# Re-ordering the softmax and weight-split work of the last attention stage of a fused two-block transformer kernel

## The edit

In the fox stage every engine's split of slot s + 2 moves to the head of slot s, on ScalarE and VectorE alike; before, it came inside or behind the two softmax steps. VectorE's `qk_norm` in slots 3 and 4 moves from behind both steps to between them. The two roots of slot 2, which shared one logarithm and one exponential table load, become two calls of `qk_roots`, and TensorE's sums for them come at its steps 3 and 5 instead of 2 and 3. For the two memory units VectorE writes scaled logits to SBUF and takes the maximum there, and ScalarE reads them from there; before, both read PSUM. In the feed-forward layer ahead, ScalarE copies the log sums (`fln`) out behind the split of its down slot 3, not ahead of it and of `qk_roots`. In the output stage one upper and one lower split move ahead of the last unit's work, and one lower split into the fox stage.

```diff
--- before.py
+++ after.py
@@ -1143,7 +1143,7 @@
                         hooks = {1: lambda: scores(i), 2: lambda: values(i - 2), 3: third,
                                  5: lambda: scores(i + 1), 6: lambda: values(i - 1)}
                         if s == 2:
-                            hooks = {2: third, 3: lambda: qk_norm(sq[:, 6:8, :])}
+                            hooks = {3: third, 5: lambda: qk_norm(sq[:, 6:8, :])}
                         narrow_slot(n.g + s, n.e + s, s, h, hooks)
                         if s > 2:
                             turned(i)
@@ -1404,11 +1404,7 @@
                         load_log()
                         fn(fz[:, 1, :], fz[:, 1, :], ACT.Ln, bias=one[:, 0:1]).then_inc(fz_log, 1)
                         rows_out(fv[:, :, 4 * P:6 * P], ps[:, 6, :].rearrange("p (t n) -> p t n", t=TT))
-                        rows_out(fln[:, :, :].rearrange("p t n -> p (t n)"), ps[:, 6, 0:SEQ], scale=-1.0 / SCALE)
                         qk_roots()
-                        n.use(5)
-                        for hh in range(12):
-                            n.use(4 + hh % 4)
                     n.g += FT
                     n.e += FT
                     n.c += FT
@@ -1418,6 +1414,11 @@
                     for s in range(FT // 2):
                         if s:
                             split(n.g + s + AHEAD, n.g + s + AHEAD)
+                        if arg[0] == 6 and s == 1:
+                            rows_out(fln[:, :, :].rearrange("p t n -> p (t n)"), ps[:, 6, 0:SEQ], scale=-1.0 / SCALE)
+                            n.use(5)
+                            for hh in range(12):
+                                n.use(4 + hh % 4)
                         if s in (5, 10):
                             pair = (s // 5 * 2 - 2, s // 5 * 2 - 1)
                             if arg[1] is not None:
@@ -1490,8 +1491,8 @@
                     if arg[0] == 3:
                         turned(7)
                         upper_out(6)
+                        split(n.g + 3, n.g + 3)
                         upper_out(7)
-                        split(n.g + 3, n.g + 3)
                     for s in range(4):
                         if arg[0] < 3:
                             if s == 0:
@@ -1615,22 +1616,18 @@
 
                         if not 0 <= u < len(FOX_UNITS):
                             return
+                        mem = FOX_UNITS[u][0] == "mem"
                         for c in range(2):
                             n.use(4 + c)
-                            if FOX_UNITS[u][0] == "mem":
+                            if mem:
                                 act_e.wait_ge(l_ready, s0 + 2 * u + c + 1)
-                                for a in range(TT):
-                                    last = fn(Lf[:, u % 2, c, a, :], ps[:, 4 + c, a * SEQ:(a + 1) * SEQ], ACT.Exp, scale=SCALE,
-                                              bias=negm[:, u % 2, c, a:a + 1], accum_out=ssum[:, u % 2, c, a:a + 1])
-                                last.then_inc(drained[4 + c], 1)
                             else:
                                 act_e.wait_ge(drained[4 + c], n.fill[4 + c])
-                                for a in range(TT):
-                                    m = P if a else SEQ
-                                    last = fn(Lf[:, u % 2, c, a, 0:m], Lf[:, u % 2, c, a, 0:m], ACT.Exp, scale=-1.0,
-                                              bias=negm[:, u % 2, c, a:a + 1], accum_out=ssum[:, u % 2, c, a:a + 1])
-                                if c:
-                                    last.then_inc(p_exp, 1)
+                            for a in range(TT):
+                                m = P if a and not mem else SEQ
+                                last = fn(Lf[:, u % 2, c, a, 0:m], Lf[:, u % 2, c, a, 0:m], ACT.Exp, bias=negm[:, u % 2, c, a:a + 1],
+                                          scale=1.0 if mem else -1.0, accum_out=ssum[:, u % 2, c, a:a + 1])
+                        last.then_inc(p_exp, 1)
 
                     def turned(u):
 
@@ -1659,35 +1656,26 @@
                         upper_out(i - 2)
 
                     for s in range(7):
+                        split(n.g + s + AHEAD, n.g + s + AHEAD)
                         if s == 0:
-                            split(n.g + 2, n.g + 2)
                             mean_log()
                             mean_root()
                             qk_squares(fqm[:, :, :], (summed, n.e + 1), free=1)
                         elif s == 1:
                             qk_squares(fq[:, 0:2, :], (summed, n.e + 2), sq[:, 6:8, :], 1)
-                            split(n.g + 3, n.g + 3)
                         elif s == 2:
-                            load_log()
-                            for d, b in ((qn, 3), (sq[:, 6:8, :], 7)):
-                                act_e.wait_ge(filled[b], n.use(b))
-                                fn(d[:, :, :].rearrange("p a n -> p (a n)"), ps[:, b, :], ACT.Ln, bias=epsc[:, 0:1],
-                                   scale=1.0 / HD).then_inc(drained[b], 1)
-                            for d, b in ((qn, 3), (sq[:, 6:8, :], 7)):
-                                act_e.wait_ge(drained[b], n.fill[b])
-                                fn(d[:, :, :], d[:, :, :], ACT.Exp, scale=-0.5).then_inc(qn_rs, 1)
-                            split(n.g + 4, n.g + 4)
+                            qk_roots(qn, 3)
+                            qk_roots(sq[:, 6:8, :])
                             qk_squares(fq[:, 2:4, :], (summed, n.e + 3), free=1)
                         else:
                             step(2 * s - 6)
                             if s < 5:
                                 qk_roots((qn, sq[:, 6:8, :])[s - 3], 3)
-                            if s == 6:
-                                split(n.g + 8, n.g + 8)
                             step(2 * s - 5)
-                            split(n.g + (9 if s == 6 else s + 2), n.g + (9 if s == 6 else s + 2))
                         if s == 3:
                             qk_squares(fq[:, 4:6, :], (summed, n.e + 4), sq[:, 6:8, :], 1)
+                        if s == 6:
+                            split(n.g + 9, n.g + 9)
                         if s >= 4:
                             act_e.wait_ge(summed, n.e + s + 1)
                             t = accT[:, s % 2]
@@ -2346,9 +2333,10 @@
                                 for b2, f2 in zip((6, 7), turned_fill[u - 2]):
                                     dve.wait_ge(filled[b2], f2)
                             if what == "mem":
-                                m = negm[:, u % 2, c, :]
-                                link(v.tensor_reduce(m, ps[:, b, :].rearrange("p (a n) -> p a n", a=TT), AX_X, ALU.max, negate=True))
-                                v.tensor_scalar(m, m, SCALE, None, ALU.mult).then_inc(l_ready, 1)
+                                v.tensor_scalar(Lf[:, u % 2, c].rearrange("p a n -> p (a n)"), ps[:, b, :], SCALE, None, ALU.mult)\
+                                    .then_inc(drained[b], 1)
+                                dve.wait_ge(drained[b], n.fill[b])
+                                v.tensor_reduce(negm[:, u % 2, c, :], Lf[:, u % 2, c], AX_X, ALU.max, negate=True).then_inc(l_ready, 1)
                                 continue
 
 
@@ -2363,11 +2351,7 @@
 
                         if not 0 <= u < len(FOX_UNITS):
                             return
-                        if FOX_UNITS[u][0] == "mem":
-                            for b in (4, 5):
-                                dve.wait_ge(drained[b], n.fill[b])
-                        else:
-                            dve.wait_ge(p_exp, u0 + u - 1)
+                        dve.wait_ge(p_exp, u0 + u + 1)
                         r = rinv[:, u % 2]
                         link(v.reciprocal(r, ssum[:, u % 2]))
                         for c in range(2):
@@ -2406,34 +2390,31 @@
                         dve.wait_ge(z_post, p0 + p + 1)
                         v.tensor_scalar(fg[:, 2 * p:2 * p + 2, :], accT[:, p % 2], 0.5, 0.5, ALU.mult, ALU.add).then_inc(gate_done, 1)
 
-                    def step(i, g=None):
+                    def step(i):
                         lower_part(i - 3)
                         logits(i)
-                        if g is not None:
-                            split(g, g)
                         gated(i - 2)
                         scaled(i)
 
                     for s in range(7):
-                        if s == 0:
-                            split(n.g + 2, n.g + 2)
+                        split(n.g + s + AHEAD, n.g + s + AHEAD)
                         if s == 2:
                             qk_norm(fqm[:, :, :], gain(1, R_MQ + 1), qn, 3)
                             qk_norm(fq[:, 0:2, :], gain(1, R_FQ), sq[:, 6:8, :])
                         if s >= 3:
                             if s >= 5:
                                 gates_of(s - 5)
-                            step(2 * s - 6, n.g + s + 1)
```

(7 more changed lines are left out.)

## The program it belongs to

```python
# last layer of the second block
q = rms_norm_2(split_heads(proj[..., :MAIN_WIDTH], FOX_HEADS), fox_q_gain[j])     # 12 heads of 64
gate = proj[..., MAIN_WIDTH:2 * MAIN_WIDTH]
qm_raw = proj[..., 2 * MAIN_WIDTH:]
o = forgetting_attention(q, k_sh, v_sh, cum_log_f)     # causal, logits + D_t - D_s, softmax over s <= t
main = merge_heads(o) * jax.nn.sigmoid(gate)
...
mem_o = memory_attention(qm_raw, mem_n, w_mem_kv[l], mem_q_gain[l], mem_k_gain[l])  # 4 heads, 256 memory tokens
mixed = jnp.concatenate([main.astype(x.dtype), mem_o.astype(x.dtype)], axis=-1)
x = x + mixed @ w_out[l]
x = x + 0.5 * swiglu_2(rms_norm_2(x, ffn2_norm[l]), ffn2_w_gate[l], ffn2_w_up[l], ffn2_w_down[l])
```

## The kernel as it stood

| what | before |
|---|---|
| time, median of 3 (lowest to highest) | 2414.14 us (2414.01 to 2417.35) |
| the profiled execution: its own time, its span | 2417.35 us, 2415.5 us |
| TensorE busy | 2342.4 us (97%) |
| VectorE busy | 1734.9 us (72%) |
| ScalarE busy | 1385.0 us (57%) |
| mean granted clock of TensorE | 0.990 |
| fox stage, 2150 to 2160 us: ScalarE, VectorE, TensorE busy of 10 us | 9.71, 7.72, 10.00 |
| the same, 2160 to 2170 us | 9.94, 7.82, 10.00 |
| the same, 2170 to 2180 us (granted clock 0.83) | 7.25, 7.79, 8.21 |
| one table load of ScalarE (L1171, L1234) in the fox stage | 1.28 us |

### Its profile

How to read it: one execution, slowest core, us unless ns; L and a number is a source line. 1 busy time by engine, 2 the same in 40 slices (tenths; PEclk the granted TensorE clock), 3 DMA queues, 4 the chain that set the end, 5 groups by cost and what they waited for, 6 DMA issues and landing times.

```text
span 2415.5 us, 35991 instructions
## 1 busy us (share of the span) xinstructions
PE 2342.4 (97%) x14116; PEld 2025.2 (84%) x14116; DVE 1734.9 (72%) x2012; ACT 1385.0 (57%) x1678; POOL 70.7 (3%) x101
## 2 busy tenths in 40 slices
PE   7999999999999999999999999798999999999998
PEld 6888877888888888788888888687888888888887
DVE  6776788787667668878876776666876677567873
ACT  6554556566455455665654654665654665476652
POOL 3000102000000002000000000000000000000000
PEclk9999999999999999999999999998999999999999
DMA  6655545455555555445555555222555555443653
GB/s 215 196 182 191 186 150 148 158 192 187 183 187 191 189 179 167 146 140 188 190 191 175 192 191 191 88 88 77 190 190 191 175 179 187 139 156 120 196 190 123
DMA packets 344289, 410.32 MB, mean 170 GB/s; under 512 B 7680, under 2 KB 291526, under 8 KB 344176
## 3 DMA queue, kind: packets, MB, share of 16 engines
q1 hardware_dynamic: 339952, 399.30, 50.0%
q0 software_dynamic: 4000, 9.37, 1.7%
q10 hardware_dynamic: 224, 0.07, 0.0%
HBM read 407.51 MB, written 1.20 MB: 169 GB/s over the span
## 4 chain that ended last, share of the span: by engine, by line
PE 76%; DVE 12%; ACT 7%; issue 4%; DMA 1%; SPq 0%; ACTq 0%; DVEq 0%
PE ps L548 44%; PE ps L551 22%; DVE wlo L1726 4%; ACT whi L1180 2%; PE ps L576 1%; DVE Lmix L1815 1%; PE ps L577 1%; PE ps L578 1%; DVE negm L1820 1%; DVE accT L1735 1%; ACT Lmix L1271 1%; ACT accT L1222 1%; PE ps L921 1%; PE ps L919 1%; PE ps L920 1%
## 5 line engine op out<-in xcount | busy, mean ns | idle before, releaser
L548 PE MATMUL ps<-h,whi 128*128 128x512 f32 x3680 | 1166.9, 398 | 2.0 <-DVE fz L2320 2.0
L1726 DVE TENSOR_TENSOR wlo<-raw,whi 128x2048 fp32r<-128x2048 f32 x377 | 863.7, 2292 | 284.5 <-ACT whi L1180 283.7
L1180 ACT ACTIVATE whi<-raw 128x2048 fp32r<-128x2048 f32 x377 | 721.0, 1915 | 241.5 <-DMA raw<-in_ffn_w_down 168.5
L551 PEld LDWEIGHTS ps<-h,wlo 128*128 128x128 f32 x3680 | 691.9, 188 | 167.8
L551 PE MATMUL ps<-h,wlo 128*128 128x256 f32 x3680 | 729.7, 279 | 0.0
L548 PEld LDWEIGHTS ps<-h,whi 128*128 128x128 f32 x3680 | 560.2, 188 | 13.5 <-issue 12.5
L548 PE MATMUL ps<-act,whi 128*128 128x512 f32 x1408 | 443.1, 396 | 0.0
L1222 ACT ACTIVATE accT<-ps 128x512 f32<-128x512 f32 x252 | 149.7, 594 | 378.7 <-PE ps L551 378.3
L551 PEld LDWEIGHTS ps<-act,wlo 128*128 128x128 f32 x1408 | 264.7, 188 | 63.1
L551 PE MATMUL ps<-act,wlo 128*128 128x256 f32 x1408 | 281.3, 281 | 0.0
L1735 DVE TENSOR_TENSOR accT<-ps,accT 128x512 f32<-128x512 f32 x212 | 146.4, 691 | 184.1 <-ACT accT L1222 182.1
(11 more groups left out here) (374 smaller groups left out, 2229.5 us busy)
## 6 DMA issues: line engine op xcount, KB each, us to landing
raw<-in_ffn_w_gate SPq DMA_DIRECT2D x88, 1024.0 KB, 5.2
raw<-in_ffn_w_up SPq DMA_DIRECT2D x88, 1024.0 KB, 5.1
raw<-in_ffn_w_down SPq DMA_DIRECT2D x88, 1024.0 KB, 5.0
raw<-in_w_in SPq DMA_DIRECT2D x30, 1024.0 KB, 5.5
raw<-in_w_gate SPq DMA_DIRECT2D x24, 1024.0 KB, 5.1
raw<-in_w_in_a SPq DMA_DIRECT2D x13, 1024.0 KB, 5.1
raw<-in_w_branch SPq DMA_DIRECT2D x12, 1024.0 KB, 5.1
raw<-in_w_o SPq DMA_DIRECT2D x8, 1024.0 KB, 5.4
```

The source lines that it names most:

```text
L548: mm(dst, whi[:, r, col:col + P], rhs, start=first, stop=False, skip_group_check=True)
L551: return mm(dst[:, 0:SEQ], wlo[:, r, col:col + P], rhs[:, 0:SEQ], start=False, stop=last, skip_group_check=True)
L1180: fn(whi[:, gr % RING, :], raw[:, gr % RING, :], ACT.Copy).then_inc(hi_done, 1)
L1726: v.tensor_tensor(wlo[:, gr % RING, :], raw[:, gr % RING, :], whi[:, gr % RING, :].bitcast(F32), ALU.subtract)\
```

## Forecast, written ahead of the run

TensorE was taken to bound the kernel, with the softmax chain just behind it. Terms of 22 us, less 4 given back and 1 for the existing wait inside the new ones, made +17 us: 2431 us, range 2420 to 2442.

## On the chip

New time over old: 1.011, so slower.

| what | before | after |
|---|---|---|
| time, median | 2415.68 us | 2441.30 us |
| lowest to highest | 2414.01 to 2417.35 | 2439.72 to 2446.45 |
| ratio after / before | | 1.011, 95% interval 1.0092 to 1.0128 |
| span of the profiled execution | 2415.5 us | 2439.1 us |
| TensorE busy, matmuls | 2342.4 us, 14116 | 2354.9 us, 14116 |

What follows compares the result with a forecast made beforehand.

Steps and rivals of the forecast that it cites:

- the main cause: Fox stage: the softmax chain runs just behind TensorE, so what lengthens it soon stops TensorE; about +20 us by slot 5.
- the start of the chain: Slots 2 and 3: separate roots and slot 3's pair of splits start unit 0's exponentials near 2159 us, +7 to +8 us.
- what the last two slots give back: End of the fox stage: slot 6 adds some 2 us; TensorE's slack and later overlap give back perhaps 4.
- the forecast 18: Fox stage: about +20 us by slot 5, some 2 more from slot 6, perhaps 4 given back.
- Which bank TensorE waits on: Fox stage: TensorE waits on full banks 4 and 5; in slot 4 bank 2's release also comes later, +5 us.
- The two extra table loads: Slot 2 of the fox stage: separate roots add two table loads on ScalarE, 2.6 us, partly in earlier idle time.
- The norm between the steps: Slot 4: VectorE's norm stands on ScalarE's roots ahead of the next step and bank 2's release, +5 us.
- The log sums: Ahead of the fox stage: the split VectorE waits for comes sooner, but the copy then holds TensorE; -1.2 us.
- The strongest way to the other side: Head splits find ScalarE and VectorE idle and delay no unit; both waits shrink, 2409 us; chance of faster 0.06.

## Looking back

### Why the prediction came too small, point by point

**The direction, and the main cause, were right.** The prediction said that ScalarE and VectorE run their softmax chain just behind TensorE, that splits at the head of each slot hold that chain back, and that TensorE then stops on PSUM banks. The head splits on both engines, put alone into the old kernel, made it 19.8 us slower (ratio 1.0076, interval 1.0059 to 1.0093); with them alone taken out of the new kernel, it was 6.9 us slower than the old one instead of 25.6. They are the main cause of the slowdown. The reason is program order: at the head of a slot VectorE sits idle for the 2.5 us until the upper split is made, then works 2.29 us on the lower one, while finished scores lie in PSUM. VectorE's wait for upper splits in the stage rose from 4.1 to 20.2 us. With only ScalarE's splits at the heads, and VectorE's left among the steps, the kernel took 2421.7 us, +6.4 (interval 4 to 10 us): the larger part of the harm came only with VectorE's splits at the heads as well. The Trainium skill, "PSUM — Partial Sum Buffer", section "Engine vs sequencer instructions", says that "ScalarE/VectorE/GpSimdE queues are strict FIFO". By that rule ready logits cannot pass a waiting split, and the trace agrees: the scores of the first softmax unit (unit 0) were done at 2152.4 us, VectorE idled 2.50 us ahead of its split of 2158.27 us, and it read the scores at 2160.48 us.

The lag of each unit's exponentials, counted from the start of the stage and against the old kernel, in microseconds (the stretch ends with VectorE's last sum of squares of the output stage, 116.33 us after its start instead of 91.30):

| | changed kernel | head splits alone | change without head splits |
|---|---|---|---|
| unit 0 (slot 3) | 11.3 | 8.1 | 3.0 |
| unit 1 | 14.0 | 8.1 | 5.8 |
| unit 2 (slot 4) | 18.6 | 12.9 | 6.1 |
| unit 3 | 20.4 | 12.9 | 7.9 |
| unit 4 (slot 5) | 24.9 | 16.8 | 9.0 |
| unit 5 | 23.3 | 17.1 | 7.5 |
| unit 6 (slot 6) | 26.0 | 19.7 | 7.4 |
| unit 7 | 24.8 | 18.5 | 7.4 |
| end of the stretch | 25.0 | 18.1 | 8.3 |

**The step that failed first is the start of the chain.** The prediction put unit 0's exponentials 7 to 8 us late, from the separate roots and the pair of splits at the head of slot 3; they were 11.3 us late. It left out the pair at the head of slot 1, where VectorE has a product to take out of PSUM. That product began at 2143.34 us instead of 2140.71, 3.5 us later from the stage's start, and with it the squares and roots behind it. The roots then added 2.7 us (the next product 6.2 us late), slot 3's pair 4.6 and the longer memory logits 0.5. The pair at the head of slot 2 added nothing that shows: ScalarE had one split between these squares and the roots before too.

**The step that failed second is what the last two slots give back.** The prediction had the chain some 20 us late by slot 5, 2 more from slot 6 and 4 given back, so 18 at the end. It was 24.9 us late at unit 4 and the stage ended 25.0 us late. Of the lag 1.6 us came back in slot 5 and 1.2 in slot 6, but slot 6's head added 2.6 between them, so nothing was left of it. The head splits alone show what each pair costs: 3.5 us in slot 1, then 4.6, 4.8, 3.8 and 2.6 in slots 3 to 6, where the prediction had 3, 4 and 2 for the last three.

**How the 8.6 us that were missing add up.** The stage came out 7.0 us above the forecast 18, of which 4.9 arose by unit 4 and 2.1 behind it; the log sums gained 0.9 us more than the 1 that the sum seems to hold for them. The other 2.5 us stay open: the two profiled executions lie 23.6 us apart, the medians 25.6.

**Which bank TensorE waits on.** The prediction had it wait on banks 4 and 5, which hold the scores, in slot 3, and on bank 2 from slot 4 on. In the stage the waits on banks 4 and 5 came to only 2.1 us, those on bank 2, which all value products share, to 8.4, and those for the squares and the product ahead of the roots to 3.9. The lateness of the chain reached TensorE mostly by bank 2.

**The clock was not in the sum.** The lengthening of the stage by 25.0 us shows as 15.3 us more idle time of TensorE and 9.8 us more time for the same 693 matmuls, whose granted clock over the stage went from 0.98 to 0.91 and to 0.71 in the worst ten microseconds, in which TensorE was busy for 4.1. Those are mixtures of its two levels, 2.4 and 1.2 GHz. How much of the 9.8 us would have been idle time at full clock was not separated: where TensorE waits on a late unit anyway, slower matmuls can fill a part of that wait.

**The two extra table loads.** The prediction put them at 2.6 us of ScalarE's time, partly hidden, and that held. With the two roots apart and nothing else changed the kernel took 3.4 us more (ratio interval 1.0000 to 1.0019), of which the stage's own trace shows 1.5. A root with its two loads takes 3.9 us in the new kernel: 1.28 us of load, 0.69 of logarithm, 1.28, 0.63 of exponential. The Trainium skill, "ScalarE: Activation LUTs", section "What ACT_TABLE_LOAD costs", gives 1283 ns for the load, which the trace shows, and a drain of some 1380 ns beside it for each switch. Here no such drain stands between them: the logarithm that began at 2147.81 us ran 0.69, the next load began at 2148.51 and its exponential at 2149.81. The measurement decides.

**The norm between the steps.** The prediction put it at 5 us. Alone it cost 2.9 us (ratio interval 1.0000 to 1.0020). The mechanism was as described: VectorE waited 3.75 us on the roots with the release of bank 2 behind it. In the old order bank 2 came late already (TensorE waited 1.8 us for it), so part of the delay was there before. In the changed kernel TensorE's longest wait, 5.9 us, ends directly behind this norm; with the head splits alone, where the norm is in its old place, TensorE waits 7.4 us for bank 2 behind the pair of slot 5 instead. So that one wait does not tell the two causes apart; the kernels with one of them alone do.

**The memory logits through SBUF** had no term, and none was missing: alone they changed the time by 0.2 us, ratio 1.0 (0.999 to 1.001).

**The log sums.** The prediction put them at a gain of 1.2 us. From the copy of the values ahead of them to the start of the fox stage the new kernel takes 75.42 us instead of 77.33, 1.9 less. Five kernels with this part as before took 77.2 to 77.7 us and the other one with it changed 75.7, so this gain is real. TensorE's wait of 4.5 us became 2.6 and 0.4, as two shorter waits with 1.75 us of matmuls between them, and the granted clock from 2065 to 2075 us is 0.81 and then 0.85 where it was 0.65 and 0.67. The copy now holds TensorE, as the prediction said. The strongest way to the other side, that the head splits would find the engines idle and so move ahead for nothing, did not happen: ScalarE's input was there, but VectorE had to wait for each upper split, in front of products and logits that were wanted first.

### What to carry to other kernels

On an engine that works in program order, put work for a later slot behind the step that another engine is waiting for, not at the head of the slot, above all when that work itself waits for a second engine: the wait is then paid on the critical chain again and again, here in five of the six slots behind the first. When summing a delay of that kind, go through every slot in which the pattern stands, and count a give-back only where a later slot has idle time without it. Look at the lag of a repeated instruction from a common start: whether it grows, stays or shrinks tells at once which slots cost.

### What the runs showed of the hardware

Where a chain left TensorE waiting in many pieces, here of up to 5.9 us, the granted clock was lower too: with 17.1 us of waits in 116 us its mean was 0.91, and the same 693 matmuls took 99.3 us instead of 89.5. In the kernel with the head splits alone, with 14.3 us of waits, the clock was 0.94 and the 692 matmuls on record took 95.0 us. In the changed kernel without the head splits, with 7.4 us of waits, it was 0.97 and 92.2 us. So the cost of such waits shows a second time in the busy time of the matmuls around them. How much of it the clock adds to the kernel's time was not measured.

A switch of ScalarE between logarithm and exponential took the 1.28 us of its table load here, and nothing beside it shows: the load begins as the logarithm ends (2148.51 us), and the exponential as the load ends (2149.81 us).
